# Two transformer blocks on one core: the sums of weight quarters in the perceptrons are made on another engine

**Trace summary.** How to read it: one execution, slowest core, us unless ns; L and a number is a source line. 1 busy time by engine, 2 the same in 40 slices (tenths; PEclk the granted TensorE clock), 3 DMA queues, 4 the chain that set the end, 5 groups by cost and what they waited for, 6 DMA issues and landing times.

```text
span 1945.6 us, 32866 instructions
## 1 busy us (share of the span) xinstructions
PE 1919.5 (99%) x14082; PEld 1653.4 (85%) x14082; DVE 1332.9 (69%) x1751; ACT 838.4 (43%) x1257; POOL 118.7 (6%) x126
## 2 busy tenths in 40 slices
PE   8999999999999999999999999999999999999998
PEld 6877897888788998978989888898887778898897
DVE  5576868576687777676545687677566768777665
ACT  4243744254453444443324454344345545344342
POOL 1155100000000000020000000000002300000000
PEclk9999999999999999999999999999999999999999
DMA  8222404137132332333220223233242113233231
GB/s 270 88 65 66 136 10 143 36 120 130 44 109 87 109 104 92 104 94 108 89 86 26 84 89 107 87 108 109 87 139 73 49 44 109 87 108 109 87 108 44
DMA packets 138641, 182.12 MB, mean 94 GB/s; under 512 B 4853, under 2 KB 103365, under 8 KB 138112
## 3 DMA queue, kind: packets, MB, share of 16 engines
q1 hardware_dynamic: 135392, 168.91, 26.8%
q0 software_dynamic: 3104, 11.11, 2.8%
HBM read 172.66 MB, written 7.34 MB: 93 GB/s over the span
## 4 chain that ended last, share of the span: by engine, by line
PE 94%; DVE 3%; ACT 1%; issue 1%; DMA 0%; DVEq 0%; ACTq 0%
PE X L1579 20%; PE M L1491 19%; PE M L1492 19%; PE M L1493 19%; PE X L642 3%; PE M L1552 1%; PE M L1554 1%; PE M L1553 1%; PE M L1905 1%; PE X L1882 1%; PE X L1762 1%; PE X L1893 1%; PE X L1731 1%; DVE w_lo L2372 1%; PE X L1493 0%
## 5 line engine op out<-in xcount | busy, mean ns | idle before, releaser
L1492 PE MATMUL M<-u,raw_lo 128*128 128x512 f32 x728 | 287.9, 396 | 0.0
L1491 PE MATMUL M<-u,w_hi 128*128 128x512 f32 x728 | 287.9, 395 | 0.0
L1493 PE MATMUL M<-u,w_hi 128*128 128x512 f32 x728 | 286.1, 393 | 0.0
L1995 ACT ACTIVATE w_hi<-raw 128x2048 fp32r<-128x2048 f32 x113 | 215.6, 1908 | 96.2 <-PE M L1554 43.5
L2050 ACT ACTIVATE us<-X 128x256 f32<-128x256 f32 x156 | 60.2, 386 | 426.9 <-PE X L1579 426.9
L2522 DVE TENSOR_TENSOR h<-h,M 128x512 f32<-128x512 f32 x184 | 123.7, 685 | 144.6 <-PE M L1493 144.5
L1579 PE MATMUL X<-t,w_hi 128*128 128x256 f32 x936 | 173.2, 282 | 0.0
L1493 PEld LDWEIGHTS M<-u,w_hi 128*128 128x128 f32 x728 | 137.6, 189 | 32.8
L1491 PEld LDWEIGHTS M<-u,w_hi 128*128 128x128 f32 x728 | 136.8, 188 | 30.8
L1492 PEld LDWEIGHTS M<-u,raw_lo 128*128 128x128 f32 x728 | 136.7, 188 | 29.8
L2372 DVE TENSOR_TENSOR w_lo<-raw,w_hi 128x2048 fp32r<-128x2048 f32 x56 | 128.1, 2289 | 32.5 <-ACT w_hi L1995 32.5
(11 more groups left out here) (529 smaller groups left out, 4564.5 us busy)
## 6 DMA issues: line engine op xcount, KB each, us to landing
raw<-in_w_up_dram SPq DMA_DIRECT2D x48, 1024.0 KB, 5.4
raw<-in_w_down_dram SPq DMA_DIRECT2D x48, 1024.0 KB, 5.1
raw<-in_w_in_dram SPq DMA_DIRECT2D x12, 1024.0 KB, 8.3
raw<-in_a_w_in_dram SPq DMA_DIRECT2D x12, 1024.0 KB, 5.3
h<-in_x_dram SPq DMA_DIRECT2D x16, 256.0 KB, 7.7
raw<-in_w_mk_dram SPq DMA_DIRECT2D x4, 1024.0 KB, 5.1
raw<-in_w_mv_dram SPq DMA_DIRECT2D x4, 1024.0 KB, 5.4
raw<-in_w_out_dram SPq DMA_DIRECT2D x4, 1024.0 KB, 6.5
```

The costliest lines, as they stand in the source:

```text
L1491: mm(dst, wh, xh, start=start, stop=False)
L1492: mm(dst, wl, xh, start=False, stop=False)
L1493: return mm(dst, wh, xl, start=False, stop=stop)
L1995: nc.scalar.activation(hi_of(n)[:, :, :], raw[:, n % 4], ACT.Copy).then_inc(S["w_hi_ready"], 1)
```

**Old kernel.**

| | before |
|---|---|
| profiled execution, us | 1947.52 |
| span in the profile, us | 1945.6 |
| granted TensorE clock | 0.999 |
| TensorE matmuls busy | 1919.5 us (99%) |
| VectorE busy | 1332.9 us (69%) |
| ScalarE busy | 838.4 us (43%) |
| GpSimd busy | 118.7 us (6%) |
| first step of the sums (1024 elements per partition), VectorE | 39 x 1219 ns |
| second and third step (512 each), VectorE | 39 x 692 ns each |
| GpSimd, product over 1536 elements (L1470) | 8 x 2743 ns |
| GpSimd, product over 256 elements (L1468) | 8 x 607 ns |
| GpSimd, sum of two 512-element rows (L1454) | 6 x 1422 ns |
| VectorE, residual of a gained row of 512 (L2403, x_lo) | 8 x 747 ns |
| weight block of the up matrix, issue to landing | 5.4 us |

**Computes.**

```python
def sq_relu_mlp(h, w_up, w_down):
    u = jax.nn.relu(h @ w_up)
    return (u * u) @ w_down
...
h = h + sq_relu_mlp(rmsnorm(h, ln_mlp[layer]), w_up[layer], w_down[layer])
```

**Patch.** The three steps of `block_sums` are taken from VectorE's program and issued by GpSimd, with the same operands, waits and increments. In VectorE's order they stood between the residuals of a down block (`lo`) and those of the next up block (`group_lo`); on GpSimd those of one perceptron follow each other in a loop, held back only by the arrival of the weights and by the products of the block two before. GpSimd's other work around them stays in its order: the sums of the first perceptron stand before the additions of `fold_acc`, those of the second before the loads of `bias`.

```diff
--- before.py
+++ after.py
@@ -1447,6 +1447,33 @@
             pool.wait_ge(S["bias_ev"], 1)
             pool.dma_start(bias_rows, biasrow[:].unsqueeze(1).to_broadcast([16, P, 384])).then_inc(S["st_bias"], 16)
             pool.wait_ge(S["st_bias"], 16)
+
+            def block_sums(n, k):
+
+                j = FAST[n]
+                s_ = w_sum[:, j % 2]
+                x_ = quarters(raw, n).rearrange("p m (q c) -> p q m c", c=P)
+                if k == 0:
+                    arrived(pool, n)
+                    if j % 13 < 2:
+                        pool.wait_ge(S["acc_done"], DONE[n - MLP_AT[n][1]])
+                    else:
+                        pool.wait_ge(S["st_mm"], 7 * (j - 1))
+                    nc.gpsimd.tensor_tensor(s_[:, 0:2], x_[:, 1:3], x_[:, 0:1].to_broadcast([P, 2, 4, P]), ALU.add).then_inc(S["st_sum"], 1)
+                elif k == 1:
+                    pool.wait_ge(S["st_sum"], 3 * j + 1)
+                    nc.gpsimd.tensor_tensor(s_[:, 2], s_[:, 1], x_[:, 1], ALU.add).then_inc(S["st_sum"], 1)
+                else:
+                    pool.wait_ge(S["st_sum"], 3 * j + 2)
+                    nc.gpsimd.tensor_tensor(s_[:, 3], s_[:, 2], x_[:, 3], ALU.add).then_inc(S["st_sum"], 1)
+
+            def sums(nth):
+                for n in FAST:
+                    if MLP_AT[n][0] == nth:
+                        for k in range(3):
+                            block_sums(n, k)
+
+            sums(0)
             for c in range(1, KT):
                 pool.wait_ge(S["fold_sq"], c + 1)
                 if c > 1:
@@ -1455,6 +1482,7 @@
             pool.wait_ge(S["acc_evac"], ACC[N_GLR])
             for c in range(4):
                 pool.dma_start(w_gk2[32 * c:32 * c + GLR, :], A["a_w_gk2_2"][0][:, c * P:c * P + P]).then_inc(S["ld_gk"], 16)
+            sums(1)
             pool.wait_ge(S["acc_evac"], ACC[N_KV])
             for c in range(3):
                 pool.dma_start(bias[c][:], bias_skewed(c)).then_inc(S[f"ld_bias{c}"], 16)
@@ -1469,6 +1497,7 @@
                 s_ = sc[c % 3][:, 1:4].rearrange("p a b n -> p (a b) n")
                 nc.gpsimd.tensor_tensor(s_, s_, r_[:, 2:8].unsqueeze(2).to_broadcast([P, 6, 256]),
                                         ALU.mult).then_inc(S["sw_p"], 1)
+            sums(2)
 
 
         @block.tensor
@@ -2426,25 +2455,6 @@
                             norm_step(i, c_, j, h[:, c_, :], V(wname, woff + c_), lo_, hi_)
                 norm_step(i, 7, j, h[:, 7, :], V(wname, woff + 7), lo_, hi_)
 
-            def block_sums(n, k):
-
-                j = FAST[n]
-                s_ = w_sum[:, j % 2]
-                x_ = quarters(raw, n).rearrange("p m (q c) -> p q m c", c=P)
-                if k == 0:
-                    arrived(dve, n)
-                    if j % 13 < 2:
-                        dve.wait_ge(S["acc_done"], DONE[n - MLP_AT[n][1]])
-                    else:
-                        dve.wait_ge(S["st_mm"], 7 * (j - 1))
-                    TTO(s_[:, 0:2], x_[:, 1:3], x_[:, 0:1].to_broadcast([P, 2, 4, P]), ALU.add).then_inc(S["st_sum"], 1)
-                elif k == 1:
-                    dve.wait_ge(S["st_sum"], 3 * j + 1)
-                    TTO(s_[:, 2], s_[:, 1], x_[:, 1], ALU.add).then_inc(S["st_sum"], 1)
-                else:
-                    dve.wait_ge(S["st_sum"], 3 * j + 2)
-                    TTO(s_[:, 3], s_[:, 2], x_[:, 3], ALU.add).then_inc(S["st_sum"], 1)
-
             def group_lo(n, k):
 
                 from_, hi_, to_ = groups(n)[k]
@@ -2528,10 +2538,6 @@
                         c_ = 4 * b + c - 1
                         if c_ >= 0:
                             norm_step(i_, c_, j_, h[:, c_, :], gain(c_), lo_, hi_, low_first=wname == "fold" and c_ == 6)
-
-                def sums(i):
-                    for k in range(3):
-                        block_sums(n + i, k)
 
                 if nth == 0:
                     dve.wait_ge(S["st_bias"], 16)
@@ -2556,7 +2562,6 @@
                 comb(nth, 3, fname, foff)
                 up_out(n + 2, 0)
                 comb_lo(nth, 3)
-                sums(4)
                 group_lo(n + 4, 0)
                 up_out(n + 2, 1)
                 group_lo(n + 4, 1)
@@ -2568,7 +2573,6 @@
                     add(i - 1, 3)
                     lo(n + i + 1)
                     if i < 28:
-                        sums(i + 2)
                         group_lo(n + i + 2, 0)
                         group_lo(n + i + 2, 1)
                     up_even(n + i)
```

**After the run.** Run time went up by 0.53%.

The changed kernel takes 1960.55 us (median of 13 runs) beside 1950.71 us for the kernel before, a ratio of 1.0053 with a 95% interval of 1.0041 to 1.0066. The forecast was 1948.8 us, no change. The profiled execution after took 1959.93 us with a span of 1958.1 us, 12.5 us more than the span before.

The account below looks back on a forecast made before the run. TensorE was taken to bound the kernel where the change acts; 2.6 us per round off VectorE and GpSimd's 4.0 to 5.5 us sum to zero on its path, giving 1948.8 us, range 1946.5 to 1953 us.

Parts of the forecast that it names:

- TensorE bounds the perceptrons, and taking 2.6 us per round from VectorE brings nothing.: In the three perceptrons TensorE waited for nothing, so 2.6 us less on VectorE per 21.2 us round, 39 times, saves nothing.
- The regular round absorbs the contention.: In each round VectorE's snapshot input keeps 1.3 us; later additions slip some 2 us, given back by the 2.6 us removed.
- So the sum on TensorE's path is zero.: Across the perceptrons' rounds, the change adds and saves nothing on TensorE's path: 1948.8 us, no change.
- A VectorE operation beside a GpSimd addition takes 1.79 us in place of 0.75 us.: Contention price for VectorE beside GpSimd's sums: 1.79 us instead of 0.75 us, ending 0.5 us after GpSimd's operation.
- GpSimd's three additions take 4.0 to 5.5 us.: GpSimd's added sums per round: 1.9 to 2.8 us for the first, 1.0 to 1.4 us for each other.
- The strongest way to the slower side: GpSimd's additions run long or block both ways; late snapshot costs TensorE some 0.5 us in 37 rounds: 1967 us.

**Why the prediction was wrong.**

The main cause of the measured loss is GpSimd's sums for the first seven-product block of each perceptron. They run at the perceptron's start, while VectorE prepares the first down block, and in the first perceptron they hold VectorE up by 3.6 us where TensorE has a margin of 1.35 us; in the second it is 4.3 us against 1.7 us, in the third 3.7 us against 1.3 us. With only those three sets of sums (of 39) on GpSimd the kernel took 1957.64 us beside 1948.53 us for the kernel before, 9.1 us more where the whole change cost 9.8 us; with all sums left on VectorE and the three sets made on GpSimd as an extra it took 1958.6 us.

- **TensorE bounds the perceptrons, and taking 2.6 us per round from VectorE brings nothing.** Right. With 33 of the 39 sets moved and the six at the starts kept on VectorE, the kernel took 1947.82 us beside 1947.21 us for the kernel before.
- **The regular round absorbs the contention.** Right. The round is 21.2 us long before and after, and TensorE waits for nothing in it. From one perceptron's start to the next TensorE's delay against the kernel before stayed the same within 0.15 us. The round had more room than forecast: VectorE's additions into the residual stream, which read an accumulator, weren't held up (682 ns on average, 685 ns before), and what was held up was mainly the residual of the activations (1.87 us on average in place of 1.22 us).
- **So the sum on TensorE's path is zero.** This is the step that failed. I had worked out the margin in one regular round (640 to 686 us) and took it for all 39. The first block of a perceptron isn't in such a round: its weights land while VectorE makes residuals and sums of activations for the standard blocks, each needed soon. The list of TensorE's waits before shows no wait there, and I read that as slack. The margin was 1.35 us in the first perceptron, and no row of a wait list tells that; it has to be read as the distance between the end of the residual (556.35 us) and the start of the down block (557.70 us).
- **A VectorE operation beside a GpSimd addition takes 1.79 us in place of 0.75 us.** The mechanism was right, and at the start of the first perceptron it made 3.75 us of 2.29 and 2.31 us of 1.22, twice. I had this price in hand and didn't ask where the same pair would meet outside the regular rounds. The Trainium skill states in "SBUF — State Buffer", section "Who interferes with whom", that a VectorE instruction with two inputs in SBUF contends with a GpSimd instruction that reads SBUF. By the section "Summary: rules for kernel authors" of that page of the Trainium skill the one that issues second is blocked until the first has finished. The trace agrees: the three held operations all have two such inputs, and they ended 2.15, 1.08 and 1.08 us after the GpSimd operation beside each, about what they take alone (2.29, 1.22 and 1.22 us).
- **GpSimd's three additions take 4.0 to 5.5 us.** Under-sized: the first took 2.48 us on average, within the estimate of 1.9 to 2.8 us, but the others 1.8 us each and not 1.0 to 1.4 us, since GpSimd also waits for VectorE (1.29 us when it doesn't). Where both engines were busy, 541.98 to 549.93 us, the three took 7.95 us.
- **The strongest way to the slower side was a late snapshot, 0.5 us in each of 37 rounds.** The right contention, but the wrong place: nothing was lost in the rounds, and 3.3 to 4.0 us at each of three starts.
- **What no step held** is the clock. A wait of 2.2 us in the first perceptron was followed by 3.5 us at a granted clock of 0.51, which added 1.7 us to it. The loss doesn't hang on that: in the profiled execution of the kernel with the three sets as an extra the clock stayed full through the perceptrons, and TensorE lost 3.5 to 3.8 us at each start.

Later isn't better by itself. With the first sums held back until the residual of the first down block was made, the kernel took 1961.91 us: TensorE then waited up to 3.0 us for an accumulator that VectorE emptied late. With the first block's sums alone back on VectorE it took 1952.22 us; the 3.7 us over the kernel before came from the second block's sums, which there began right behind them; with both blocks' sums back on VectorE nothing measurable was left.

**What to carry to other kernels.**

A wait list without entries says that an engine never waited; it doesn't say by how much a wait was missed. Before something is put beside a busy engine, measure the margin (end of the producer to start of the consumer) in every stage where the new work will run, the start of a loop above all, and not only in its regular round. Work moved to an engine whose operations hold up those of the engine it relieves (here 1.22 us became 2.31 us) is no relief where the relieved engine is needed soon. Keeping the first iterations where they were is what cost nothing here; a later start of the moved work only moved the loss.

**What the runs showed of the hardware.**

- VectorE and GpSimd take turns by whole operations, and either can be the one that waits. In the kernel with 33 sets on GpSimd, its addition of 690.14 us held VectorE's until it was through, and VectorE's then held GpSimd's next one, which took 2.16 in place of 1.30 us:

```profile
690.14 2.40 POOL L1464 TENSOR_TENSOR w_sum<-raw 128x1024 f32<-128x1024 f32 x1 [15.14 <-DMA raw<-in_w_up_dram]
692.62 2.16 POOL L1467 TENSOR_TENSOR w_sum<-w_sum,raw 128x512 f32<-128x512 f32 x1
...
690.95 2.67 DVE L2520 TENSOR_TENSOR u<-us,u 128x1024 fp32r<-128x1024 f32 x1 [0.73 <-ACT u L2102]
```

- VectorE operations that read an accumulator were not held. In the changed kernel all 184 of these additions of 512 elements, each with one input in an accumulator, took 682 ns on average and at most 691 ns; before it was 685 ns on average. Here two of them took their usual 1.28 us together beside a GpSimd addition, where the forecast had them wait:

```profile
695.66 2.41 POOL L1462 TENSOR_TENSOR w_sum<-raw 128x1024 f32<-128x1024 f32 x1 [17.17 <-DMA raw<-in_w_up_dram]
...
695.55 1.28 DVE L2532 TENSOR_TENSOR h<-h,M 128x512 f32<-128x512 f32 x2
```

- An operation with a single tensor input can be held too: in the kernel with the later sums a TENSOR_SCALAR of 256 elements took 2.50 us in place of 0.35 us.
- In the changed kernel the granted clock fell to its lower level after a wait of 2.20 us in the first perceptron, and not after one of 2.5 us in the second. With the three first sets alone moved to GpSimd it fell after the waits in both (0.83 on average over 560 to 570 us and over 1130 to 1140 us), and with the three sets as an extra after none of three waits of 2.2 to 2.5 us. What tells these waits apart isn't shown here.
